# Reordered recurrence values loaded in four paced groups, begun at the projection's last product

## The chip, the cores and the metric

The kernel runs on one core of one Trainium2 chip. The metric is the device time of one execution in microseconds (us), taken as the median of several runs. Five engines work in parallel and meet at semaphores: TensorE (PE; its weight loads are listed as PEld), VectorE (DVE), ScalarE (ACT), GpSimd (POOL) and SyncE (SP). SP issues almost all DMA transfers here; 16 DMA engines move the bytes.

## The reference, cut to what matters

One layer of a hybrid model, over 16 meta tokens and 1024 tokens of width 1024: an input projection, three mixers side by side (a diagonal state space, a gated linear recurrence, a differential attention), an output projection, and a mixture of 16 experts. The change lies in the recurrence:

```python
def _gla_chunk(state, q, k, v, log_f):
    c = q.shape[2]
    cum = jnp.cumsum(log_f, axis=2)
    causal = jnp.tril(jnp.ones((c, c), dtype=bool))[None, None, :, :, None]
    rel = cum[:, :, :, None, :] - cum[:, :, None, :, :]
    decay = jnp.where(causal, jnp.exp(jnp.where(causal, rel, 0.0)), 0.0)
    scores = jnp.einsum('bhtd,bhsd,bhtsd->bhts', q, k, decay)
    out = jnp.einsum('bhts,bhsv->bhtv', scores, v) + jnp.einsum('bhtd,bhdv->bhtv', q * jnp.exp(cum), state)
    last = cum[:, :, -1:, :]
    new_state = jnp.exp(last[:, :, 0, :, None]) * state + jnp.einsum('bhsd,bhsv->bhdv', k * jnp.exp(last - cum), v)
    return new_state, out
```

Four heads of 64 channels; v is 1024 x 256 in all; chunks of 64 tokens.

## The kernel before, in words

The kernel runs in stages: projection (0 to about 338 us), recurrence (338 to 422), attention with output projection and router (422 to about 711), experts (to the end). Each engine has its own list of instructions in the order of the code; nothing is scheduled at run time except through semaphores.

**Projection.** 11 sections of columns, each in two halves of 128 columns and three pieces of tokens, give `NJ` jobs. PE multiplies (line 464), counts `proj_done`, ACT copies out (line 403). The jobs of the values are also transposed by PE (line 546, counted by `v_turned`) and copied by ACT (lines 379 to 382, counted by `v_copied`). The recurrence's values v belong to the first six such copies; SP then stores them to the DRAM tensor `v_d` (line 962), well before the projection ends.

**Recurrence.** The decayed scores of a chunk of 64 are built level by level: a chunk is halved six times (levels 5 to 0), and at each level the later half of a block meets the earlier half. "even" and "odd" bring the diagonal and its neighbour. Each of these 8 levels gives a product of 32 keys by 64 queries per chunk (line 1373), and four levels share the 128 partitions of PSUM. So the values must lie in the same order as the keys of the levels: for each level, 32 partitions with the values of its keys. That is the tile `VP[half]`, 128 partitions x 2 groups of levels x 8 chunks x 256 values, one for each half of the sequence. `sp_turned_v` fills it from `v_d`, level by level in the order of `LEVELS`. One level is 32 rows of 8 KB; in `v_d`, one row holds the values of one position in all 8 chunks. Level 5 is one DMA of 32 rows, level 4 two of 16, levels 3 and 2 four of 8 each, level 1 two of 16, levels 0, "even" and "odd" one of 32 each: `NVP` = 16 DMAs and 2 MB (8 x 256 KB) per half. Every DMA adds 16 to `vp_loaded[half]`.

**Order on PE** (`pe_hgrn`): transposes of the decayed keys (lines 1285, 1288), the state updates of the first head pair (`pe_updates`, line 1301), then for j = 0 to 8 `scores(j)` (line 1373) and, one behind, `outputs(j - 1)` (lines 1399 and 1402). The state updates of the second head pair come behind `scores(1)`; they count `u_done` to 2. So the order is scores 0, scores 1, updates 1, outputs 0, scores 2, outputs 1, scores 3, outputs 2, scores 4, and so on. j runs over 2 head pairs x 2 halves x 2 quarters: outputs 0, 1 read `VP[0]`, outputs 2, 3 read `VP[1]`, and the second head pair reads both again. `outputs(0)` waits for all of `vp_loaded[0]`, `outputs(2)` for all of `vp_loaded[1]`. `scores(2)` waits for DVE's level products of the next unit, `scores(j)` from j = 2 also for the masked scores of two before (`p_ready`).

**Order on DVE** (`dve_hgrn`): level steps of a unit (lines 1250 to 1267), states of the first head pair (lines 1201, 1203), masks of the scores (line 1276, counted by `p_ready`), QC (line 1170), states of the second head pair, and so on. ACT does the exponentials of the levels (line 1045) and, after outputs 3, copies and squares the outputs (lines 1084, 1086) before it goes on with levels.

**SP** (`sp_hgrn`): `VP[0]` lies on memory that the split input x of the projection used, so its load waits for `proj_done` = `NJ`; before the change also for `v_turned` = `NV`, the last transpose of the projection's values, which PE does 1.6 us behind its last product. `VP[1]` lies where other data are in use until the second updates, so its load waits for `u_done` 2. Behind both loads SP's next work is the load of `WGLU` (line 992), which waits for scores 5.

Of the kernel before, what the change touches and what calls it, by code (L numbers as in the profile page):

```python
# [110 lines left out]
def build(nc, a, out):  # L111
    ctx = ExitStack()
    with ctx:
        def sem(name):
            return ctx.enter_context(nc.semaphore(name))
# [66 lines left out]
        v_turned, v_copied, akq_loaded = sem("v_turned"), sem("v_copied"), sem("akq_loaded")  # L182
# [16 lines left out]
        NV = len(STAGED) - NR  # L199
# [747 lines left out]
        vp_loaded = [sem("vp_loaded0"), sem("vp_loaded1")]  # L947
# [5 lines left out]


        LEVELS = [5, 4, 3, 2, 1, 0, "even", "odd"]

        def sp_store_v(sp):
            sp.wait_ge(v_copied, 6)
            for half in range(2):
                dst = v_d[512 * half:512 * half + 512].rearrange("(s t c) v -> c s t v", t=4, c=2)  # L960
                for c in range(2):
                    sp.dma_start(dst[c], V[64 * c:64 * c + 64, 1 + 4 * half:5 + 4 * half, 0:256]).then_inc(y_stored, 16)

        def sp_turned_v(sp, half):

            rows_ = v_d[512 * half:512 * half + 512].rearrange("(s c) v -> s c v", c=8)
            for q_, lv in enumerate(LEVELS):
                dst = VP[half][32 * (q_ % 4):32 * (q_ % 4) + 32, q_ // 4]
                if lv in ("even", "odd", 0):
                    sp.dma_start(dst, rows_[int(lv == "odd")::2]).then_inc(vp_loaded[half], 16)  # L970
                    continue
                h = 1 << lv
                if h >= 8:
                    for n in range(32 // h):
                        sp.dma_start(dst[n * h:n * h + h], rows_[2 * h * n:2 * h * n + h]).then_inc(vp_loaded[half], 16)
                else:
                    for i in range(h):
                        sp.dma_start(dst[i::h], rows_[i::2 * h]).then_inc(vp_loaded[half], 16)

        NVP = 3 + 1 + 2 + 4 + 4 + 2  # L980

        def sp_hgrn(sp):
            sp.wait_ge(params_loaded, 64)
            sp.dma_start(GS, a["subln_g"].to_broadcast([P, P])).then_inc(params_loaded, 16)
            sp.wait_ge(proj_done, NJ)
            sp.wait_ge(v_turned, NV)
            sp.wait_ge(y_stored, 32 * S5_T + 64)
            sp_turned_v(sp, 0)
            sp.wait_ge(u_done, 2)
            sp_turned_v(sp, 1)  # L990
            sp.wait_ge(sc_done, 12)
            sp.dma_start(WGLU, a["w_glu"].rearrange("(k p) n -> p k n", p=P)).then_inc(late_loaded, 16)
            sp.wait_ge(y_stored, 32 * S5_T)
            for m in range(2):
                sp.dma_start(YT[:, m], y_d[m * P:(m + 1) * P]).then_inc(y_loaded, 16)
            for i in range(4):
                sp.wait_ge(rope_stored[i], 16 * NR // 4)
            sp.wait_ge(o_done, 12)
            sp.dma_start(AQ, aq_d.rearrange("m p t -> p m t")).then_inc(akq_loaded, 16)
            sp.wait_ge(sc_done, 16)  # L1000
            sp.dma_start(AK, ak_d.rearrange("m p t -> p m t")).then_inc(akq_loaded, 16)
# [349 lines left out]
        def scores(pe, j):  # L1351
# [5 lines left out]
            if j >= 2:  # L1357
                pe.wait_ge(p_ready, 2 * j - 2)
            for q_, lv in enumerate(LEVELS):
                for i in range(2):  # L1360
# [17 lines left out]
        def outputs(pe, j):  # L1378
# [3 lines left out]
            if j == 0:  # L1382
                pe.wait_ge(vp_loaded[0], 16 * NVP)
            if j == 2:
                pe.wait_ge(vp_loaded[1], 16 * NVP)
            if j % 4 == 0:
# [1030 lines left out]
        def sp_rest(sp):  # L2417
            sp_hgrn(sp)
            sp_attention(sp)
            sp_final(sp, sp_experts(sp))  # L2420
# [95 lines left out]
```

## Time and profile before

| what | value |
|---|---|
| median of 3 runs | 1233.31 us (1231.43 to 1236.84) |
| profiled execution: time / span | 1232.14 us / 1230.3 us |
| PE busy | 1091.0 us (89%) |
| PEld busy | 870.2 us (71%) |
| DVE busy | 838.2 us (68%) |
| ACT busy | 626.8 us (51%) |
| POOL busy | 451.9 us (37%) |
| mean granted TensorE clock | 0.962 of full |
| hardware DMA queue: packets, MB, share of 16 engines | 82784, 169.91, 40.4% |
| instruction queue (q8): packets, MB | 44, 0.72 |

The span runs from the first to the last instruction; the device time holds 1.84 us more. Busy shares are means over stages with different limits. The granted clock is 1.0 (2.4 GHz) or 0.5 (1.2 GHz) in each stretch. In lists of instructions, a bracket at the end of a row gives the time for which the engine was idle before it and what ended that; "issue" there means that the engine waited for nothing that the profile shows. The products of lines 464, 1301, 1373, 1399 and 1402 are float32, and the profile lists two matmuls for each one of the recurrence: `scores(j)` has 128 rows, one `pe_updates` 64.

### The profile page before, as it was taken

The page shows a single profiled execution, that of the slowest core. Times are in us where ns is not written, and L with a number is a line of the kernel's source. Part 1 is how long each engine was busy: PE and PEld are TensorE (multiplying, and loading weights), DVE is VectorE, ACT ScalarE, POOL GpSimd, SP SyncE. Part 2 cuts the span into 40 slices and gives each one's busy share as a digit, 9 for nine tenths or more (in the row PEclk, how much of TensorE's full clock was granted, in tenths as well). Part 3 has the DMA queues.
Part 4 walks back from the last instruction along what each step waited for, and adds up shares of the span by engine and source line. Part 5 has one row for each costly group of instructions (what it writes and reads, how often), then busy time and mean ns, then how long its engine had stood idle before and what let it go on. Part 6 is the DMA issues. An engine that isn't in the chain of part 4 may idle for free. (4 is left out here: it accounts for less than half of the span.)

```text
span 1230.3 us, 21721 instructions
## 1 busy us (share of the span) xinstructions
PE 1091.0 (89%) x6998; PEld 870.2 (71%) x6998; DVE 838.2 (68%) x1211; ACT 626.8 (51%) x987; POOL 451.9 (37%) x294
## 2 busy tenths in 40 slices
PE   4899898999978879999999918999999999999994
PEld 4898798989967445555555416878877787878872
DVE  4797847565287345544444187888887889898986
ACT  5522111176332444434333225878676777877863
POOL 1130211131101001111111123777866786977960
PEclk9999999999978979999999959999999999999998
DMA  7216334332053530011111575589899878776443
GB/s 258 89 35 89 105 95 127 99 93 73 16 111 101 199 114 1 28 43 52 45 59 69 195 270 200 178 272 337 279 382 370 286 252 274 252 257 206 115 155 156
DMA packets 89476, 194.95 MB, mean 158 GB/s; under 512 B 9248, under 2 KB 32032, under 8 KB 88752
## 3 DMA queue, kind: packets, MB, share of 16 engines
q1 hardware_dynamic: 82784, 169.91, 40.4%
q0 software_dynamic: 6624, 24.12, 8.3%
q8 instruction: 44, 0.72, 0.2%
q14 instruction: 24, 0.20, 0.0%
HBM read 220.60 MB, written 31.51 MB: 205 GB/s over the span
## 5 line engine op out<-in xcount | busy, mean ns | idle before, releaser
L2175 PE MATMUL ps<-split 128*128 128x512 f32 x1728 | 415.6, 396 | 21.0 <-DVE split L2273 13.2
L2175 PEld LDWEIGHTS ps<-split 128*128 128x128 f32 x1728 | 319.5, 189 | 98.9 <-DVE split L2273 21.0
L2221 ACT CAST split<-weights 128x1024 fp32r (+1 forms) x288 | 298.0, 1052 | 107.8 <-PE ps L2175 90.3
L2273 DVE TENSOR_TENSOR split<-weights,split 128x1024 fp32r<-128x1024 f32 x216 | 303.7, 1460 | 49.9 <-ACT split L2221 48.9
L464 PE MATMUL ps<-xsplit,wsplit 128*128 128x384 f32 (+2 forms) x1440 | 241.7, 326 | 2.5 <-POOL wsplit L236 2.5
L2118 POOL TENSOR_TENSOR split<-weights,split 128x1024 fp32r<-128x1024 f32 x72 | 199.7, 2774 | 106.1 <-ACT split L2221 105.5
L464 PEld LDWEIGHTS ps<-xsplit,wsplit 128*128 128x128 f32 x1440 | 228.4, 191 | 3.7 <-POOL wsplit L236 2.9
L236 POOL TENSOR_TENSOR wsplit<-mem,wsplit 128x1024 fp32r<-128x1024 f32 x22 | 57.1, 2595 | 249.2 <-ACT wsplit L319 249.2
L1753 PE MATMUL ps<-mem 128*128 128x512 f32 x256 | 116.9, 600 | 5.0 <-DVE mem L1584 4.8
L1556 DVE TENSOR_REDUCE sml<-ps 128x1 f32<-128x1040 f32 (+7 forms) x64 | 46.6, 769 | 81.8 <-PE ps L1698 81.8
L1640 ACT COPY mem<-ps 128x512 f32<-128x512 f32 (+3 forms) x48 | 21.5, 481 | 137.3 <-PE ps L1715 88.5
L1504 POOL TENSOR_TENSOR sml<-sml 128x4 f32<-128x4 f32 x8 | 8.1, 1014 | 213.2 <-DVE sml L1577 213.2
L1753 PEld LDWEIGHTS ps<-mem 128*128 128x128 f32 x256 | 46.2, 190 | 54.1 <-issue 53.0
L319 ACT CAST wsplit<-mem 128x1024 fp32r<-128x1024 f32 x22 | 23.2, 1054 | 87.2 <-DMA mem<-in_w_in 87.2
L2145 POOL DMA_INDIRECT h_d<-par,sml x22 | 53.0, 2409 | 3.4 <-issue 2.8
L1612 ACT ACTIVATE mem<-ps,sml 128x1040 f32<-128x1040 f32 (+7 forms) x64 | 47.0, 735 | 0.0
L1721 PE MATMUL ps<-mem 128*128 128x128 f32 x288 | 39.3, 282 | 7.3 <-ACT mem L1640 7.3
L1698 PE MATMUL ps<-mem 64*128 64x400 f32 (+6 forms) x224 | 44.2, 511 | 0.0
L1721 PEld LDWEIGHTS ps<-mem 128*128 128x128 f32 x288 | 34.7, 191 | 13.3 <-ACT mem L1640 12.6
L2105 POOL DMA_INDIRECT con<-xn_d,sml x24 | 34.8, 1449 | 19.4 <-POOL sml L2102 19.4
L403 ACT COPY mem<-ps 128x384 f32<-128x384 f32 (+2 forms) x48 | 20.4, 450 | 40.2 <-PE ps L464 31.7
L1570 DVE SCALAR_TENSOR_TENSOR mem<-mem,sml 128x1040 f32<-128x1040 f32 (+7 forms) x32 | 34.3, 1073 | 1.1
(417 smaller groups left out, 1394.5 us busy)
## 6 DMA issues: line engine op xcount, KB each, us to landing
weights<-in_w_down SPq DMA_DIRECT2D x26, 2048.0 KB, 15.8
weights<-in_w_gate SPq DMA_DIRECT2D x50, 1024.0 KB
weights<-in_w_up SPq DMA_DIRECT2D x50, 1024.0 KB
mem<-in_w_in SPq DMA_DIRECT2D x22, 512.0 KB, 4.3
mem<-in_x SPq DMA_DIRECT2D x10, 512.0 KB, 3.6
mem<-in_w_out SPq DMA_DIRECT2D x1, 4096.0 KB, 12.9
h_d<-mem SPq DMA_DIRECT2D x8, 512.0 KB, 2.6
xn_d<-mem SPq DMA_DIRECT2D x8, 512.0 KB, 2.6
```

Source lines behind the costliest of these rows:

```text
L236: nc.gpsimd.tensor_tensor(WLO[i], RAW[i], WHI[i].bitcast(F32), ALU.subtract).then_inc(wlo_ready, 1)
L464: mm = nc.tensor.matmul(ps[:, n % 6, 0:hi - lo], w[slot_of(h)][:, k % 4, P * m:P * m + P], x[:, k, lo:hi], start=(k == 0 and p_ == 0), sto ...
L1556: nc.vector.tensor_reduce(NMX[:, 2 * (n % 2) + c:2 * (n % 2) + c + 1], logits(c)[:, KEY0:KEY0 + keys_of(n)], AX.X, ALU.max, negate=True).t ...
L1612: f(PR_[n % 2][:, c, 0:nk], logits(c)[:, KEY0:KEY0 + nk], ACT.Exp, bias=NMX[:, o:o + 1], accum_out=SUM[:, o:o + 1]).then_inc(exp_done, 1)
L1698: mm = nc.tensor.matmul(logits(c)[:, s:e], AQ[R, h, P * i:P * i + P], AK[R, h, s - lo:e - lo], start=(e != hi), stop=True, skip_group_chec ...
L1721: nc.tensor.matmul(b[:, 0:P], AT[n % 2][:, k], V[:, 1 + k, vc], start=(k == 0), stop=False)
L1753: mm = nc.tensor.matmul(ps[:, 2 + 3 * h, :], mix(k)[:, P * t:P * t + P], WO[:, k, 512 * h:512 * h + 512], start=(k == 0), stop=(k == KD - 1))
L2118: nc.gpsimd.tensor_tensor(WL[place % RING], raw(kind, k, q), WH[place % RING].bitcast(F32), ALU.subtract).then_inc(wl_pool, 1)
L2145: pool.indirect_dma_start(h1_d, bass.IndirectOffsetOnAxis(ap=sixc[:, 1 - par:2 - par], axis=0), YE, None, compute_op=ALU.add).then_inc(ye_ ...
L2175: mm = nc.tensor.matmul(ps[:, bank + h, :], x, w[place % RING][:, 512 * h:512 * h + 512], start=(k == 0 and p_ == 0), stop=(k == n - 1 and ...
L2221: nc.scalar.copy(WH[place % RING], raw(kind, k, q)).then_inc(wh_ready, 1)
L2273: nc.vector.tensor_tensor(WL[place % RING], raw(kind, k, q), WH[place % RING].bitcast(F32), ALU.subtract).then_inc(wl_dve, 1)
```

## The change

Two things change, both on SP.

1. A table `VP_LOADS` holds the number of DMAs of each level. Ahead of the third, fifth and seventh level SP waits until everything issued so far into this half has landed (`vp_loaded[half]` at 48, 176 and 224). So each half is loaded in four groups of two levels (512 KB each), of 3, 8, 3 and 2 DMAs.
2. The wait for `v_turned` ahead of the first load is gone; the load begins when the projection's last product is done.

```diff
         LEVELS = [5, 4, 3, 2, 1, 0, "even", "odd"]
+        VP_LOADS = [1, 2, 4, 4, 2, 1, 1, 1]
...
             rows_ = v_d[512 * half:512 * half + 512].rearrange("(s c) v -> s c v", c=8)
+            issued = 0
             for q_, lv in enumerate(LEVELS):
                 dst = VP[half][32 * (q_ % 4):32 * (q_ % 4) + 32, q_ // 4]
+                if q_ and q_ % 2 == 0:
+                    sp.wait_ge(vp_loaded[half], 16 * issued)
+                issued += VP_LOADS[q_]
                 if lv in ("even", "odd", 0):
...
-        NVP = 3 + 1 + 2 + 4 + 4 + 2
+        NVP = sum(VP_LOADS)
...
             sp.wait_ge(proj_done, NJ)
-            sp.wait_ge(v_turned, NV)
             sp.wait_ge(y_stored, 32 * S5_T + 64)
             sp_turned_v(sp, 0)
```

The order of SP's instructions at the first load, before. L984 is the DMA ahead of it; in each row stand the tile written and the source, the shape, the semaphores waited for and a count where rows repeat:

```order
L984 DMA sml<-in_subln_g 128x128 [waits params_loaded]
L975 DMA mem<-v_d 32x2048 [waits y_stored,v_turned,proj_done]
L975 DMA mem<-v_d 16x2048 x2
L975 DMA mem<-v_d 8x2048 x4
L978 DMA mem<-v_d 8x2048 x4
L978 DMA mem<-v_d 16x2048 x2
L970 DMA mem<-v_d 32x2048 x3
L975 DMA mem<-v_d 32x2048 [waits u_done]
```

And after the change (the same statements are lines 989, 980, 983 and 975 now), the same place, up to the first DMA of the second load:

```order
L989 DMA sml<-in_subln_g 128x128 [waits params_loaded]
L980 DMA mem<-v_d 32x2048 [waits y_stored,proj_done]
L980 DMA mem<-v_d 16x2048 x2
L980 DMA mem<-v_d 8x2048 [waits vp_loaded0]
L980 DMA mem<-v_d 8x2048 x3
L983 DMA mem<-v_d 8x2048 x4
L983 DMA mem<-v_d 16x2048 [waits vp_loaded0]
L983 DMA mem<-v_d 16x2048
L975 DMA mem<-v_d 32x2048
L975 DMA mem<-v_d 32x2048 [waits vp_loaded0]
L975 DMA mem<-v_d 32x2048
L980 DMA mem<-v_d 32x2048 [waits u_done]
```

No DMA has moved against another; three waits for the load's own landings stand between them, and `v_turned` is gone from the first. The second load gets the same three waits, for `vp_loaded1`.

The instructions of PE are the same in both, in the same order. This is where it uses the loads (before's lines; 1301 is the updates, 1399 and 1402 the outputs, 1373 the scores), from scores 1 to the head of outputs 0:

```order
L1373 MATMUL ps<-mem 32x64 [waits ke_done,qe_done]
L1373 MATMUL ps<-mem 32x64 x63
L1301 MATMUL ps<-mem 64x64 [waits state_ready,kt_copied]
L1301 MATMUL ps<-mem 64x64 x31
L1399 MATMUL ps<-mem 64x64 [waits qc_ready,p_ready,state_ready,vp_loaded0]
L1399 MATMUL ps<-mem 64x64
L1402 MATMUL ps<-mem 64x64 x4
```

The last L1301 counts `u_done` to 2, which releases the second load on SP; the first L1399 is where the first load is waited for.

## Rows read from the trace of the kernel before

**Rows 1.** Waits of the engines, 336 to 380 us: us in total, times, longest us

```profile
PE ps L1373 <- issue: 7.4, 2, 6.3
DVE mem L1201 <- PE ps L1301: 3.1, 2, 1.7
PE ps L1399 <- DMA mem<-v_d: 2.6, 1, 2.6
```

**Rows 2.** Timeline of PE, 335 to 395 us: start, us, instruction, idle before

```profile
335.76 0.70 PE L464 MATMUL ps<-xsplit,wsplit 128*128 128x384 f32 x3
...
337.52 0.52 PE L546 MATMUL ps<-con,mem 128*128 128x128 f32 x3 [0.41 <-ACT mem L380]
...
340.71 2.05 PE L1301 MATMUL ps<-mem 16*64 16x64 f32 x64
342.70 1.61 PE L1373 MATMUL ps<-mem 64*32 64x64 f32 x77
345.45 2.36 PE L1373 MATMUL ps<-mem 64*32 64x64 f32 x127 [1.14 <-issue]
354.12 1.96 PE L1373 MATMUL ps<-mem 64*32 64x64 f32 x52 [6.31 <-issue]
356.01 3.19 PE L1301 MATMUL ps<-mem 16*64 16x64 f32 x58
...
363.17 3.83 PE L1373 MATMUL ps<-mem 64*32 64x64 f32 x128
...
369.51 2.46 PE L1373 MATMUL ps<-mem 64*32 64x64 f32 x128
374.53 0.33 PE L1399 MATMUL ps<-mem 64*64 64x64 f32 x4 [2.57 <-DMA mem<-v_d]
...
377.35 3.62 PE L1373 MATMUL ps<-mem 64*32 64x64 f32 x128
...
394.01 0.37 PE L1402 MATMUL ps<-mem 128*64 128x64 f32 x1 [1.58 <-issue]
```

**Rows 3.** Timeline of SP's DMA issues, both loads

```profile
338.12 2.67 SPq L975 DMA_DIRECT2D mem<-v_d  x7
340.83 3.89 SPq L978 DMA_DIRECT2D mem<-v_d  x6
344.76 1.51 SPq L970 DMA_DIRECT2D mem<-v_d  x3
359.56 3.52 SPq L975 DMA_DIRECT2D mem<-v_d  x7
```

**Rows 4.** DMA queues, 347.8 to 351.2 us, then 351.2 to 354.1: packets, MB, share

```profile
q1 hardware_dynamic: 113, 0.52, 85.5%
...
q8 instruction: 1, 0.02, 2.8%
```

**Rows 5.** DMA share in 40 slices of 0.5 us, 338 to 358 us

```profile
DMA  0098999191735949789899885473551000100000
```

**Rows 6.** DMA issues, 335 to 400 us: KB each, median us to landing

```profile
mem<-y_d SPq DMA_DIRECT2D x2, 512.0 KB, 4.8
mem<-in_w_glu SPq DMA_DIRECT2D x1, 512.0 KB, 3.5
```

**Rows 7.** Timeline of DVE, 342 to 386 us

```profile
356.86 1.29 DVE L1276 TENSOR_TENSOR mem<-ps,con 128x512 f32<-128x512 f32 x2
359.57 0.23 DVE L1201 COPY mem<-ps 128x64 f32<-128x64 f32 x1 [1.41 <-PE ps L1301]
...
368.15 1.27 DVE L1276 TENSOR_TENSOR mem<-ps,con 128x512 f32<-128x512 f32 x2
...
380.99 1.29 DVE L1276 TENSOR_TENSOR mem<-ps,con 128x512 f32<-128x512 f32 x2 [2.99 <-PE ps L1373]
```

**Rows 8.** Windows: busy us (count) of PE, PEld, DVE, ACT, POOL; clock, DMA share, GB/s

```profile
352.80:366.50 13.70, 12.38 (x280) 11.15 (x283) 11.76 (x37) 2.59 (x5) 0.00 (x0) 0.50 0.34 66
...
376.80:380.20 3.40, 3.40 (x107) 3.28 (x110) 1.20 (x4) 0.00 (x0) 0.00 (x0) 0.50 0.00 0
```

## The prediction, made before the changed kernel had run

> **What bounds the kernel now.** I read the page first: PE is busy 89% of the span, so what costs time in a stage is what makes PE wait. The change touches two loads that SP issues at 338.12 and 359.56 [rows 3], so the waits between 336 and 380 us come next [rows 1]. PE loses 7.4 us there in two stops inside the scores, marked "issue", and 2.6 us at the outputs for the second load. DVE's 3.1 us are waits for the updates on PE. The timeline of PE [rows 2] gives the places: 77 matmuls, a stop of 1.14 us, 127 matmuls, a stop of 6.31 us until 354.12, then no pause until scores 3 end at 369.51 + 2.46 = 371.97, then 2.57 us of waiting for the second load.
>
> What is the stop of 6.31 us? The matmuls behind it belong to the same scores(1), whose inputs were ready when it began; nothing that the profile shows was waited for. What the DMA rows show: from 347.8 to 351.2 the hardware queue has 113 packets and no instruction packet moves; one moves between 351.2 and 354.1 [rows 4], and PE goes on at 354.12. The load keeps the DMA engines at 0.8 or more through most of 346 to 350 and dies away at about 353.5 [rows 5]. So the stop looks like a piece of PE's own program that arrived late because the load stood ahead of it. A similar stop with no such load in flight took 1.58 us (before 394.01, [rows 2]); that is about what a piece of program costs here without competition.
>
> **The chain that sets the time.** scores(1), updates(1) and then `u_done` start the second load at 359.56; it lands 15.0 us later (374.53) and PE has waited 2.57 us for it. From there PE works almost without pause to the end of the stage, so what outputs(2) gains is gained by the kernel. Two more limits stand close: DVE's masks, and TensorE's clock.
>
> **Step 1, the start.** The last product ends at 335.76 + 0.70 = 336.46, the last transpose at 338.04 [rows 2]. The first load begins at about 336.5 instead of 338.12: 1.6 us earlier. Worth nothing by itself: outputs(0) came behind the updates, at about 359 [rows 2], after the load's last packets at about 355 [rows 5]. Nothing else queues on SP behind it that anyone wants early.
>
> **Step 2, the length of a paced load.** The issues cost the same: 2.67 + 3.89 + 1.51 = 8.1 us [rows 3]. New are four tails, from a group's last issue to its landing and SP's waking, where there was one. The nearest rows: a single DMA of 512 KB lands 3.5 us after its issue began, two take 4.8 [rows 6]; the load's own first packets show within 1 us of its start (third slice, [rows 5]). A group moves 512 KB, part of it during its own issues. Lower end 1.5 us a tail, 8.1 + 6.0 = 14.1 us; upper end 3.1 (3.5 less 0.4 of issue), 8.1 + 12.4 = 20.5 us. The unpaced load took about 17 us the first time and 15.0 the second, with 8.5 and about 5 us of backlog behind the last issue, so an unpaced load was also far from its issue time. I take 2.2 us a tail, near the middle: 17 us. The first load then lands at 353.5.
>
> **Step 3, the stop in scores(1).** Ends: it stays at 6.31, or is 0. With at most one group in flight, and pauses in which nothing is, the program packet meets a short queue. I take the 1.6 us of the row with idle DMA engines: PE resumes at 347.81 + 1.6 = 349.4, 4.7 us earlier. The stop of 1.14 us stays.
>
> **Step 4, `u_done`.** Behind the stop came 52 matmuls and the updates, until 359.5: 5.4 us, all at clock 0.50 [rows 8], which had fallen 5 us into PE's stop. With a short stop I expect the full clock: 52/128 of 2.46 is 1.0 us, and the first updates took 2.05 [rows 2]: 349.4 + 3.1 = 352.5. So the second load starts at about 352.6, 7.0 us earlier (4.7 if the clock falls anyway). SP is free: group 4 of the first load was issued by about 351.3.
>
> **Step 5, the second load.** 352.6 + 17 = 369.6 against 374.5: 4.9 us earlier, although it takes 2.0 longer. The ends of step 2 make this 366.7 to 373.1.
>
> **Step 6, who is next.** outputs(0) finds the first load landed at 353.5, a new wait of about 1 us that costs nothing, because scores(2) needs DVE's levels, done at 356.86, anyway. DVE itself moves by only 1.41 us: that is what it waited for the updates [rows 7]. Its masks of scores(2) were done at 369.4, now 368.0; ready for outputs(2) at 369.6. Its next masks (380.99) waited 2.99 us for PE, so their floor is 380.99 - 2.99 - 1.41 = 376.6; PE ends scores(4) at 369.6 + 2.8 (374.53 to 377.35, outputs(2)) + 2.5 to 3.6 = 374.9 to 376.0. DVE is then just the later one, by under 1.7 us, and most of this is taken up by outputs(3), which follows scores(4) on PE without it. I charge 0.2. A gain above about 5 us at this place would run into that floor.
>
> **Step 7, the clock.** After a stop of 6.31 us the granted clock was 0.50 (1.2 instead of 2.4 GHz) for 13.7 us, after one of 2.57 for 3.4 us [rows 8]. At 0.50 a scores(j) takes 3.83 us instead of 2.46 [rows 2]: 0.36 us lost per us of low clock. Before, the stretch behind the second load cost 3.4 x 0.36 = 1.2 us, and the 13.7 us ahead of it cost more, part of it on the chain (step 4). Now PE ends scores(3) earlier: from outputs(0) at 353.5 to scores(2) at 357, outputs(1), scores(3), it is 364.6 at full clock and 369.7 at half. So it idles 0 to 5 us before 369.6. I take 3 us and 8 us of low clock behind it: 2.9 us, 1.7 more than before.
>
> **Sum.** -4.9 + 0.2 + 1.7 = -3.0 us. On the profiled execution, 1232.14 - 3.0 = 1229.1. That one lies 1.2 below the median of 1233.31, inside its runs; on the median the same difference gives 1230.3, and I predict 1230.
>
> **What a page says against it.** The stop before 354.12 coincides with a single late instruction packet [rows 4]. The Trainium skill ("Runtime: NRT & Kernel Launch", Instruction fetch mechanics) says that the next page of a program is fetched while the present one runs and that crossing a page is mostly hidden; "DMA: Bandwidth & Descriptors" (Queues, rings and completion order) says that a DMA engine takes turns between its queues. By both, an unpaced load could hold up one packet only briefly, the stop would be something else, and pacing would not shorten it; that is rival B below, whose time comes from rows. The trace speaks against it: PE did stop 6.31 us, with the packet moving only when the load thinned out.
>
> **Rivals.**
>
> A. *More than forecast.* The stop goes and the idle before outputs(2) stays near 2.6 us, so the clock behaves as before or better, and the load is at its short end (14 to 15 us). outputs(2) at 367.5 is 7 us earlier, DVE's floor takes back about 1, one low stretch less gives 1.2: -7, or 1226. For it: half the length of the unpaced load was backlog. Against: the floor of DVE. 20%.
>
> B. *The stop is not the load's.* It stays at 6.31 and `u_done` at 359.5; the paced load of 17 us lands 376.6, 2.0 later; PE idles 4.7 us instead of 2.57, with some 1.5 us more of low clock: +3.5, or 1236.8. For it: no row names what PE waited for, and a stop of 1.14 us came when the load was just beginning. 15%.
>
> C. *Pacing takes the place of the stop.* Place: the second load, by its four tails. At 20.5 us, begun at 352.6, it lands at 373.1; PE has idled 4 to 8 us, and 13.7 us of low clock cost 4.9 instead of 1.2: -1.4 + 3.7 = +2.3. If the stop shortens only by 3 us, `u_done` comes at about 356.5, the load lands at 377.0, +2.5 + 3.7 = +6.2, or 1239.5; with the whole stop it is +9.7. It decides from the point at which the load takes longer than 15.0 us plus what `u_done` has gained. For it: eight small DMAs in group 2, whose issue alone is over 4 us, and no packet moves in three gaps. Against: the unpaced load was held back by itself. 13%, of which most ends above 1239.
>
> The forecast (a gain of 0.5 to 6 us) has 52%. 0.5% of this kernel, 6.2 us, is about what a measurement can tell from no change. Faster by more than that needs A and a little more than its middle, or a second gain in the clock: 21%. Slower by more is C with part of the stop left: 10%. Within: 69%. The range of 8 in 10 runs from A's end (1225) to between B and C (1238).
>
> **What would show it.** In the changed profile: first issue at about 336.5; PE's stop after the 127 matmuls at 1 to 2.5 us, an instruction packet moving in a gap between groups; SP with three waits for DMA in each load; second load begun at 352 to 354; PE waiting for it at outputs(2), longer than 2.57 us, until 368 to 371. Step 3 is wrong if the stop stays over 4 us; step 2 if a paced load takes under 14 or over 20 us; step 6 if DVE, not the DMA, ends the wait; step 7 if the clock before 394 is 0.50 for under 4 or over 12 us. Everything outside 336 to 400 us should only move as a whole; a difference that arises elsewhere refutes the sum, not only a term.

## The result and the profile after: 0.5% slower

| | before | after |
|---|---|---|
| median (runs) | 1231.28 us (20) | 1238.49 us (20) |
| ratio, 95% interval | | 1.0054 [1.0034, 1.0074] |
| profiled span | 1230.3 us | 1239.1 us |
| stage: end of the last product (line 464) to the first product of the attention | 86.0 us | 93.2 us |
| stops of PE inside scores 0 and 1 | 1.14 + 6.31 us | 3.20 us |
| first load, first issue to PE going on | | 22.8 us |
| second load, first issue to PE going on | 15.0 us | 23.6 us |
| start of outputs(2), counted from the end of the last product | 38.1 us | 42.7 us |

I had forecast a gain of 3 us. The kernel lost 7.2 us by the medians, and the stage lost 7.2 us by the two profiles (93.15 - 85.99); that the two agree so closely is in part luck, because the stage itself varies by about 3 us between profiles of one kernel (see the experiments). The other 1.6 us between the two spans lie outside it: 0.7 ahead of the stage and 1.0 behind. What lies ahead varies without cause in this change: in the fourteen profiles of this study the last product ends between 333.9 and 340.4 us. I therefore count from that end below.

SP's issues after the change, in the form of [rows 3] (start, us from the first issue to the end of the last, count):

```profile
337.14 6.79 SPq L980 DMA_DIRECT2D mem<-v_d  x7
343.98 7.78 SPq L983 DMA_DIRECT2D mem<-v_d  x6
351.80 4.34 SPq L975 DMA_DIRECT2D mem<-v_d  x3
356.19 8.48 SPq L980 DMA_DIRECT2D mem<-v_d  x7
364.71 6.28 SPq L983 DMA_DIRECT2D mem<-v_d  x6
371.04 5.09 SPq L975 DMA_DIRECT2D mem<-v_d  x3
```

The first load begins at once behind the last product (337.12). Its 16 issues now take until 356.14, where 8.1 us had been enough. What SP waited for in between (us in total, times, longest):

```profile
SPq L980 <- DMA mem<-v_d: 10.0, 2, 5.8
SPq L975 <- DMA mem<-v_d: 6.6, 2, 3.7
SPq L983 <- DMA mem<-v_d: 6.4, 2, 3.9
```

Six waits, 23.0 us together, 3.8 each on average; behind each load's last group stands a fourth tail (356.14 to 359.98, and 376.13 to 379.83). 3.8 is a mean: the waits of the first load took 4.2, 3.9 and 2.9 us, those of the second 5.8, 2.5 and 3.7. PE after the change (compare [rows 2]):

```profile
343.36 3.65 PE L1377 MATMUL ps<-mem 64*32 64x64 f32 x204
350.21 1.67 PE L1377 MATMUL ps<-mem 64*32 64x64 f32 x52 [3.20 <-issue]
351.80 3.51 PE L1305 MATMUL ps<-mem 16*64 16x64 f32 x64
359.98 0.48 PE L1403 MATMUL ps<-mem 64*64 64x64 f32 x4 [4.67 <-DMA mem<-v_d]
...
370.56 2.46 PE L1377 MATMUL ps<-mem 64*32 64x64 f32 x128
379.83 0.48 PE L1403 MATMUL ps<-mem 64*64 64x64 f32 x4 [6.80 <-DMA mem<-v_d]
...
383.96 4.15 PE L1377 MATMUL ps<-mem 64*32 64x64 f32 x128
388.04 0.39 PE L1403 MATMUL ps<-mem 64*64 64x64 f32 x4
...
412.00 8.80 PE L1351 MATMUL ps<-mem 128*128 128x512 f32 x16 [1.67 <-ACT mem L1077]
```

The reader is to see two things. The stops in the scores have gone from 7.45 us to 3.20, as hoped. And PE now waits for both loads, 4.67 and 6.80 us, where it had waited 2.57 for one. Behind the stop, from 350.7, and again behind the second wait the matmuls are at half clock (scores(4) take 4.15 us at 383.96; the two windows follow, columns as in [rows 8]):

```profile
350.70:367.70 17.00, 12.33 (x272) 10.92 (x262) 16.15 (x44) 5.24 (x8) 0.00 (x0) 0.50 0.54 115
378.00:388.20 10.20, 8.37 (x179) 7.26 (x180) 0.10 (x2) 0.00 (x0) 0.00 (x0) 0.50 0.04 9
```

What a tail is made of shows in the DMA share of the first one, 40 slices of 0.105 us from 338.5 (the end of group 1's last issue) to 342.7 (the first issue of group 2); the slices count a packet where it begins, and packets of under 512 B hardly show:

```profile
DMA  4219959906979996000500000000000000050000
```

The group's last data packet begins at 340.5. Behind it only 17 packets of under 512 B of this load begin, the last at 341.5 (and one program packet at 342.2); SP's next issue comes at 342.63. So for 2.1 us none of the load's data packets begins: the last packets end, the landing is reported, SP wakes. This is the longest such stretch. In six others it is 0.8 to 1.9 us (the first load's last tail is left out, as the second load's data lie over it); the rest of each tail is data still on its way. The Trainium skill gives a transfer issued from GpSimd ("DMA: Bandwidth & Descriptors", Anatomy of one DMA — SWDGE (gpsimd) path) a fixed part of about 2 us, most of it the confirmation that the last byte has landed, independent of size. The transfers here are issued by SP, and the trace shows 0.8 to 2.1 us behind the last data packet; the measurement decides.

### The profile page after: what moved, and what is told of

Its sections match the earlier page's. It is cut to its first block and busy times, and to the rows that moved or that the text cites. A ratio compares the mean times of both kernels' runs of the same rounds, so it can differ in the third digit from the quotient of the medians.

```text
span 1239.1 us, 21721 instructions
## 1 busy us (share of the span) xinstructions
PE 1097.6 (89%) x6998; PEld 874.7 (71%) x6998; DVE 834.9 (67%) x1211; ACT 627.7 (51%) x987; POOL 450.4 (36%) x294
## 5 line engine op out<-in xcount | busy, mean ns | idle before, releaser
L464 PE MATMUL ps<-xsplit,wsplit 128*128 128x384 f32 (+2 forms) x1440 | 245.3, 329 | 3.5 <-POOL wsplit L236 3.5
L464 PEld LDWEIGHTS ps<-xsplit,wsplit 128*128 128x128 f32 x1440 | 231.8, 193 | 4.6 <-POOL wsplit L236 3.8
L319 ACT CAST wsplit<-mem 128x1024 fp32r<-128x1024 f32 x22 | 23.2, 1054 | 81.5 <-DMA mem<-in_w_in 81.5
L403 ACT COPY mem<-ps 128x384 f32<-128x384 f32 (+2 forms) x48 | 20.5, 450 | 43.7 <-PE ps L464 37.9
## 6 DMA issues: line engine op xcount, KB each, us to landing
weights<-in_w_down SPq DMA_DIRECT2D x26, 2048.0 KB, 17.8
```

Of the source, the lines that this page charges most:

```text
L464: mm = nc.tensor.matmul(ps[:, n % 6, 0:hi - lo], w[slot_of(h)][:, k % 4, P * m:P * m + P], x[:, k, lo:hi], start=(k == 0 and p_ == 0), sto ...
```

## Experiments

The stage and outputs(2) are from each kernel's profile, counted from the end of the last product; "stops" are those inside scores 0 and 1; the loads run from the first issue to PE going on, where PE waited for it. Ratios are against the kernel before; each kernel has one profile, which need not be a typical run. Theory T, formed on the two traces: the early start is harmless, the pacing of the first load shortens the stop but gives it back, and the pacing of the second load makes the loss, since every group costs a landing tail. The rivals are named where they are tested.

| kernel | first load begins at | groups, first / second load | stops | first load | second load | outputs(2) | stage | ratio, 95% interval |
|---|---|---|---|---|---|---|---|---|
| before | v_turned | 1 / 1 | 7.45 | | 15.0 | 38.1 | 86.0 | |
| after | product | 4 / 4 | 3.20 | 22.8 | 23.6 | 42.7 | 93.2 | 1.0054 [1.0034, 1.0074] |
| early_only | product | 1 / 1 | 6.9 | | 15.2 | 37.7 | 85.8 | 0.9991 [0.9964, 1.0018] |
| paced_only | v_turned | 4 / 4 | 4.1 | 23.4 | 23.2 | 44.6 | 93.9 | 1.0079 [1.0050, 1.0107] |
| paced_first | product | 4 / 1 | 3.0 | 23.3 | | 36.4 | 82.9 | 1.0021 [1.0001, 1.0041] |
| paced_first_b (the same) | product | 4 / 1 | 2.7 | 22.6 | | 36.0 | 85.9 | 1.0007 [0.9980, 1.0034] |
| paced_second | product | 1 / 4 | 6.85 | | 21.3 | 43.6 | 92.7 | 1.0058 [1.0029, 1.0087] |
| two_groups | product | 2 / 2 | 1.7 | 18.7 | 18.2 | 33.3 | 79.1 | 0.9971 [0.9944, 0.9998] |
| two_groups_b (the same) | product | 2 / 2 | 1.6 | 17.8 | 17.8 | 32.7 | 82.6 | 0.9983 [0.9960, 1.0007] |
| first_two | product | 2 / 1 | 1.6 | 18.7 | | 31.0 | 80.4 | 0.9990 [0.9969, 1.0012] |
| two_in_flight | product | 4 / 4, overlapped | 5.2 | | 15.2 | 35.8 | 83.7 | 0.9996 [0.9968, 1.0023] |
| load0_late | scores(1) | 1 / 1 | 1.3 | 17.5 | | 43.2 | 89.8 | one run |
| filled | product | 4 / 4 | 2.9 | 24.0 | | 48.9 | 96.9 | 1.0107 [1.0077, 1.0138] |
| filled7 | product | 4 / 4 | 3.0 | 22.9 | | 42.4 | 89.8 | 1.0047 [1.0020, 1.0075] |

**Which of the two parts costs.** Undo the pacing (early_only):

```diff
             sp.wait_ge(proj_done, NJ)
-            sp.wait_ge(v_turned, NV)
```

> The first load begins at the last product, and neither load is paced. Stage length is measured from the end of the last product (line 464) to the first product of the attention (line 1693): 86.0 us before, 93.2 after the change. Theory T (the loss is the second load, lengthened from 15.0 to 23.6 us by four landing tails of 3.7 us each): without pacing there is no loss; the first load begins 1.6 us earlier, the stop inside scores(1) ends 0 to 1.6 us earlier and so does everything behind it: stage 84.5 to 86.5 us, time ratio 0.997 to 1.001. Rival S (the early start is at fault, by traffic beside the last transposes and beside the program packets): stage 89 us or more, ratio above 1.003.

Measured: stage 85.8, ratio 0.9991. The early start is harmless and, alone, nearly worthless: the stop stayed at 6.30 us and `u_done` came only about 0.6 us earlier. Rival S has fallen. The other half, paced_only, is the changed kernel with

```diff
+            sp.wait_ge(v_turned, NV)
             sp.wait_ge(y_stored, 32 * S5_T + 64)
```

> Both loads paced in four groups, first load held for v_turned as before. Theory T: as the changed kernel or up to 1.6 us worse, because the first load lands 1.6 us later and SP is free later for the second: stage 93 to 95 us, ratio 1.005 to 1.009. Rival S: near before, stage 86 to 88 us.

Measured: 93.9 and 1.0079; the whole loss, and a little more, as T expects.

**Which load.** In `sp_turned_v`, for the first load alone:

```diff
-                if q_ and q_ % 2 == 0:
+                if half == 0 and q_ and q_ % 2 == 0:
```

> Early start; the first load paced, the second not. Theory T: the second load begins at about 356 us, as in the changed kernel, and takes 15 to 17 us instead of 23.6, so outputs(2) start at 371 to 373 (374.5 before, 379.8 after); with 1 to 2 us of extra low clock for the wait at outputs(0), stage 83 to 87 us, ratio 0.997 to 1.001. Rival L (the first load, which PE now waits 4.7 us for at outputs(0), is what costs): stage stays above 90 us.

> The kernel paced_first again: its first profile had a stage of 82.9 us (3 shorter than before) while its median was 0.2% above the kernel before, and that profiled run was the fastest of its ten. If the stage varies from run to run (the length of the stop, the stretches of low clock), this profile shows 84 to 90 us. If the stage is again 83 us, the time beyond it lies outside the stage.

The two profiles gave 82.9 and 85.9, so the stage does vary from run to run. The start of outputs(2) repeats (36.4 and 36.0); the difference lies behind it, in other stretches of half clock. The gated products (line 1351), for one, took 7.11 us in the first profile and 8.80 in the second:

```profile
401.36 7.11 PE L1351 MATMUL ps<-mem 128*128 128x512 f32 x16 [1.76 <-ACT mem L1077]
406.17 8.80 PE L1351 MATMUL ps<-mem 128*128 128x512 f32 x16 [1.67 <-ACT mem L1077]
```

So a difference of 3 us between two stages proves little by itself. The medians, 1.0021 and 1.0007, say "no gain" and do not separate from each other; the first lies above T's range. Either way the loss is gone with the second load's pacing. What the first load's pacing takes out of the stop (4 us), PE gives back at outputs(0), where it waited 5.11 us in both profiles. And with `half == 1` instead:

> Early start; the first load not paced, the second paced in four groups. Theory T: the stop of about 6.3 us stays, u_done as before, and the second load takes 23 to 24 us instead of 15.0: outputs(2) 8 to 9 us later than with neither paced, and the longer idle adds 1 to 4 us of low clock: stage (end of the last product to first product of the attention; 86.0 us before, 85.8 early start alone) 94 to 98 us, ratio 1.007 to 1.011; the worst of all. Rival L (the first load's pacing is what costs): stage 86 to 88.

Measured: 92.7 and 1.0058. The load took 21.3 us, not 23 to 24: on its own it does not share the DMA engines with the last group of the first load, as it does after the change, where the second load begins (356.19) just behind that group's last issue (356.14). SP's wait ahead of its second group is 3.0 us here and 5.8 after the change. PE, in this kernel:

```profile
353.60 1.96 PE L1377 MATMUL ps<-mem 64*32 64x64 f32 x52 [6.85 <-issue]
...
380.32 0.48 PE L1403 MATMUL ps<-mem 64*64 64x64 f32 x4 [8.62 <-DMA mem<-v_d]
```

Against early_only the stage is 6.9 us longer by this edit alone. T stands; rival L has fallen. That it is "the worst of all" did not hold: it equals the changed kernel within the intervals.

**Is it the number of tails?** One wait instead of three in each load, 11 and 5 DMAs:

```diff
-                if q_ and q_ % 2 == 0:
+                if q_ == 4:
```

> As the changed kernel, but two groups of 1 MB (11 and 5 DMAs) instead of four of 512 KB, so one wait in each load instead of three. If every group costs a landing tail of its own (3.7 us each measured after the change, 14.6 in a load of 22.8), a load of two groups takes 8.1 + 2 tails of 4 to 5.5 = 16 to 19 us, outputs(2) come at 373 to 377, stage 86 to 90 us, ratio 0.999 to 1.004. Rival Q (the eight small DMAs of group 2 are slow, however grouped): the load stays above 20 us and the stage above 91.

```profile
337.52 2.68 SPq L980 DMA_DIRECT2D mem<-v_d  x7
340.25 8.65 SPq L983 DMA_DIRECT2D mem<-v_d  x6
348.94 1.51 SPq L975 DMA_DIRECT2D mem<-v_d  x3
```

```profile
345.65 2.36 PE L1377 MATMUL ps<-mem 64*32 64x64 f32 x127 [0.30 <-issue]
349.38 1.18 PE L1377 MATMUL ps<-mem 64*32 64x64 f32 x52 [1.36 <-issue]
356.19 0.48 PE L1403 MATMUL ps<-mem 64*64 64x64 f32 x4 [3.65 <-DMA mem<-v_d]
...
366.85 2.46 PE L1377 MATMUL ps<-mem 64*32 64x64 f32 x128
370.81 0.33 PE L1403 MATMUL ps<-mem 64*64 64x64 f32 x4 [1.50 <-DMA mem<-v_d]
```

The loads took 18.7 and 18.2 us, which is the issues (8.1) and two tails, of 5.3 us each in the first load and 5.1 in the second on average; rival Q has fallen. The tail behind 1 MB is longer than the one behind 512 KB, so half the tails saved 4 to 5 us of a load and not half of its 15. The stop did not grow with the larger groups, it fell to 0.30 + 1.36, less than with four: `u_done` came 15.0 us after the last product (23.1 before, 18.2 after the change), at full clock. The stage is 6.9 us shorter than before, more than T's range, as is the ratio. A second measurement:

> The kernel two_groups again, for its interval and a second profile: stage 78 to 83 us (79.1 in its first profile; 86.0 before), a load of 18 to 19 us, ratio 0.995 to 0.998 with an upper bound below 1.

Stage 82.6, in its range, outputs(2) at 32.7 (33.3 in the first profile), but the upper bound of the ratio is 1.0007. The two medians agree on 0.2 to 0.3% faster; one interval excludes no change and the other just doesn't. It is the best version of this study, and its gain is probable rather than shown.

**Tails covered by the next group.** The groups count on two semaphores in turn, and each is issued when the one before the last has landed:

```diff
+                k = q_ // 2 % 2
+                if q_ in (4, 6):
+                    sp.wait_ge(vp_loaded[half][k], 16 * (k + sum(VP_LOADS[q_ - 4:q_ - 2])))
```

> Early start; four groups, but each is issued when the group before the last has landed (two semaphores in turn), so that the DMA engines always have the next group's work. Theory T: the tails are covered by the next group's transfers, so a load takes 15 to 18 us, near the unpaced one, with a stop in scores(1) of 3 to 6 us: stage 84 to 88 us. If the tails are a limit of throughput and not of latency, a load takes 20 us or more and the stage is above 90.

The second load takes 15.2 us, as if unpaced: the tails are latency, not lost throughput. SP waited for landings only 5.5 us in both loads together, 23.0 after the change, so this kernel is also hardly paced. But the stop is back at 5.20 us. Two groups in flight hold up PE's program nearly as much as four.

**Is the stop the load's?** The first load, unpaced, behind scores(1):

```diff
             sp.wait_ge(y_stored, 32 * S5_T + 64)
+            sp.wait_ge(sc_done, 4)
             sp_turned_v(sp, 0)
```

> The first load, unpaced, is held until scores(1) are done (about 350 us instead of 338), so that nothing is loaded while PE is in scores 0 and 1. If the stop of 6.31 us in scores(1) comes from the load's traffic ahead of PE's program packet, the two stops there (1.14 and 6.31) shrink to 3 us or less together, as the one with idle DMA engines (1.58). If it is not the load's, they stay at 6 us or more. In both cases outputs(0) wait until about 365 for the first load, and the second load comes later too: time longer by 8 to 15 us.

```profile
344.95 1.61 PE L1374 MATMUL ps<-mem 64*32 64x64 f32 x77
346.78 2.36 PE L1374 MATMUL ps<-mem 64*32 64x64 f32 x127 [0.21 <-issue]
350.24 1.18 PE L1374 MATMUL ps<-mem 64*32 64x64 f32 x52 [1.09 <-issue]
...
369.07 0.48 PE L1400 MATMUL ps<-mem 64*64 64x64 f32 x4 [15.67 <-DMA mem<-v_d]
```

The pauses stand at the same two places, behind 77 and behind 127 matmuls more, but last 0.21 and 1.09 us instead of 1.14 and 6.31 [rows 2]. So some 1.3 us come without the load's traffic and 6.1 us with it.

How the traffic reaches PE shows in the queue of instruction packets, as in [rows 4]. Here is load0_late from 345 to 350.3, the only packet of any kind in this window; its slices of 0.13 us put it at 347.8:

```profile
DMA  0000000000000000000004000000000000000000
q8 instruction: 1, 0.02, 1.2%
```

In each of the fourteen profiles one such packet begins 2.4 to 3.1 us before PE goes on behind the 127 matmuls, and the later it begins, the longer PE stands (us, counted from the end of the last product):

| first load | profiles | packet begins | PE goes on |
|---|---|---|---|
| behind scores(1) | load0_late | 9.1 | 11.5 |
| two groups | two_groups, two_groups_b, first_two | 9.0 to 9.4 | 11.7 to 11.9 |
| four groups | after, paced_first, paced_first_b, filled, filled7 | 10.2 to 10.6 | 12.8 to 13.1 |
| four groups, behind v_turned | paced_only | 11.2 | 14.3 |
| four groups, overlapped | two_in_flight | 12.3 | 15.2 |
| one group | before, early_only, paced_second | 14.0 to 14.8 | 16.9 to 17.7 |

The profile does not name the engine for which the packet is, but fourteen stops that end at nearly the same distance behind it leave little doubt that it holds PE's program.

load0_late's single run took 1238.5 us, with the stage 3.8 us longer than before; I had expected 8 to 15.

**What the low clock costs.** Unused matmuls in PE's wait for the second load of the changed kernel:

```diff
             if j == 2:
+                pe.wait_ge(p_ready, 6)
+                for _ in range(7):
+                    nc.tensor.matmul(ps[:, 0, :], ident, KP[:, 0, 0:512], start=True, stop=True)
                 pe.wait_ge(vp_loaded[1], 16 * NVP)
```

A first attempt had 14 of them:

> The changed kernel, with 14 matmuls of 128x128 by 128x512 (results unused) in PE's wait for the second load, after scores(3). They take about 6.2 us of the 6.8 us of idle there. Theory K (of the 7.2 us lost, 2 to 3.5 come from TensorE's low clock after that idle): the clock stays at 1.0 behind outputs(2), scores(4) take 2.5 instead of 4.2 us, stage 89 to 91.5 us instead of 93.2, ratio 0.002 to 0.003 below the changed kernel's. If the clock counts for nothing because the masks and levels on DVE are as late, or because the added matmuls delay outputs(2), the stage stays at 93 or more.

They took 12.3 us where I had reckoned with 6.2, and what I had named as the way to fail came about: outputs(2) were late, stage 96.9, ratio 1.0107 [1.0077, 1.0138]. Its time tells nothing of the clock, but its rows do: the clock stayed at 1.0 behind the added matmuls, and scores(4) took 2.46 us. With 7:

> The changed kernel with 7 unused matmuls of 128x128 by 128x512 in PE's wait for the second load; the 14 of the kernel filled took 12.3 us, twice the hole, so 7 take 6.1 of the 6.8 us. Theory K: outputs(2) come no later than after the change, the clock stays at 1.0 behind them, scores(4) take 2.5 instead of 4.2 us: stage 89 to 91.5 us (93.2 after the change), ratio to the kernel before 1.002 to 1.005. If the clock behind the wait counts for nothing, stage 93 or more.

```profile
376.54 6.28 PE L1391 MATMUL ps<-con 128*128 128x512 f32 x14
382.75 0.33 PE L1406 MATMUL ps<-mem 64*64 64x64 f32 x4
...
385.32 2.46 PE L1377 MATMUL ps<-mem 64*32 64x64 f32 x128
387.71 0.33 PE L1406 MATMUL ps<-mem 64*64 64x64 f32 x4
```

And where the kernel before starts outputs(3), which follow scores(4):

```profile
380.89 0.33 PE L1399 MATMUL ps<-mem 64*64 64x64 f32 x4
```

Outputs(2) start 42.4 us after the last product, nearly as after the change (42.7). From there to the start of outputs(3) PE takes 4.96 us at full clock; after the change it was 8.21 (379.83 to 388.04), before it 6.36 (374.53 to 380.89). So the low clock behind the wait costs the changed kernel 3.25 us, but the kernel before paid 1.4 of them too, and the change's part is 1.85. From outputs(2) to the end of the stage it is 47.5 us against 50.4 after the change. The medians (ratio 1.0047 against 1.0054) do not confirm it; their intervals are wider than the effect.

**The second load unpaced, with two groups in the first:**

```diff
-                if q_ and q_ % 2 == 0:
+                if half == 0 and q_ == 4:
```

> Early start; two groups in the first load, the second load not paced. If the second load gains by being unpaced (15 to 17 us instead of 18.2), outputs(2) come 1 to 3 us earlier than with two groups in both, where they still waited 1.50 us for it; the masks and levels on DVE then limit, so the stage is 78 to 80 us and the ratio within 0.001 of two_groups_b. If PE's program packets are held up by the second load's traffic, stops of 2 us or more appear between 355 and 370 us and the stage is above 82.

Stage 80.4, just above the range. Outputs(2) did come earlier, at 31.0 (33.3 and 32.7 with two groups in both), but PE then waited 1.60 us ahead of scores(4) for DVE's levels. The ratio, 0.9990, is within 0.001 of two_groups_b. What the shorter load brings does not show in the time; those 1.60 us are the part of it that DVE keeps.

## Why the prediction was wrong, by its own steps

The forecast was a gain of 3.0 us; measured were +7.2. Up to outputs(2) it was -4.9 against +4.64 (42.71 - 38.07), and its terms make up the 9.5 us between them. (My start, 1233.31, was the median of three runs, 2.0 us above that of the twenty; the forecast of the difference does not hang on it.)

- **Step 1** (1.6 us earlier, worth nothing): right. early_only shows both, 0.9991.
- **Step 2 failed**, a load of 17 us, and with it step 5. The four tails of 2.2 us each were 3.8 on average, and even my upper end, 3.1, was short. I had taken them from the landing of a single DMA [rows 6] and from the first packets of the load, and set the value near the middle. But a group is several DMAs, whose data are still on their way when the last issue ends (1.6 to 4.0 us in the seven tails looked at), and then 0.8 to 2.1 us come on top in which none of the load's data packets begins. I had also put at nothing that the second load would meet the last group of the first: its first wait took 5.8 us. The paced second load was 23.6 us, 6.6 more than forecast; without that overlap, in paced_second, it was 21.3, so about 4.3 of the 6.6 are the tails and 2.3 the overlap. The 6.6 are about two thirds of the whole error of 10.2.
- **Step 3** (the stop falls to 1.6 us, 1.14 stay; together 2.7): right in kind, and nearly in size by luck, 3.20: the long stop was twice my 1.6, and the short one, which was to stay, was gone. load0_late and the instruction packets show that the cause was the right one. The rule of the Trainium skill that I weighed against it ("Runtime: NRT & Kernel Launch", Instruction fetch mechanics: crossing a page is mostly hidden) comes near to what this program shows when no transfers compete, pauses of 0.21 and 1.09 us, and not under this load, 1.14 and 6.31; the measurement decides.
- **Step 4** (`u_done` 7.0 us earlier, at full clock; 4.7 if the clock falls): the clock fell, at 350.7, and it was 4.9. A further 0.8 us went because SP was still issuing the first load's last group, at 356.14, which I had put at 351.3: step 2's error once more. Together the second load began 2.9 us later than forecast, and 2.9 + 6.6 is the 9.5.
- **Step 6** (DVE's floor, 0.2 us): did not come into play after the change. In first_two DVE held PE for 1.60 us, by its levels and not by the masks that the step named.
- **Step 7** (3 us of idle, 8 of low clock, 1.7 us): the idle was 6.80 us and the low clock 10.2, and at this place they cost 1.85 us more than before (8.21 against 6.36), near the forecast. A second stretch of low clock at 412, where the gated products took 8.80 us instead of 7.11, cost 1.7 more. paced_first shows both values in its two profiles, so it is open whether this part belongs to the change. From outputs(2) to the end the stage lost 2.5 us (50.44 against 47.92), so its other parts gave back 1.0.

What happened was rival C: I had given it 13% and written its point down, a load longer than 15.0 us plus what its start has gained. The start had gained 4.0 (356.19 - 337.12 = 19.07 against 359.56 - 336.46 = 23.10), so the point was 19.0, and at 23.6 the load overshot it by 4.6. C's time for a stop that shortens by 3 us, +6.2, comes near the +7.2 by other terms: it had a load of 20.5 us and a start gained of 3.0. Both ends of step 2 should have been put into the sum: at 20.5 us, inside my own bounds, nothing of the gain was left.

## What to carry to other kernels

A wait for landing between two groups of transfers costs a whole latency, here 2.5 to 5.8 us, 3.8 on average, for groups of 512 KB, and it has to be multiplied by the number of groups and held against the time the load has before someone needs it. Pacing helped here only while it was coarse: one wait per load took the stop away and probably gained 0.2 to 0.3%, three lost 0.5%. And before a stall of "issue" is paid for elsewhere, ask where its gain is spent: the first load's pacing saved 4 us of stop that PE then waited at outputs(0).

## What I had not expected of the hardware

The stop did not grow with the amount in flight: with one group of 1 MB at a time PE's stops were 1.7 us, with one group of 512 KB at a time 3.20, and with two groups of 512 KB in flight 5.20. Where the gap falls seems to matter more. With two groups the instruction packet begins as early as with no load; it falls into SP's wait, 4.0 us behind the last issue ahead of it (342.9 to 346.9 in two_groups). With four groups it begins about 1.2 us later and only 0.8 us behind an issue (346.7 to 347.4 after the change). In paced_only the gaps stand 1.6 us later against PE, and the stops are 0.81 and 3.28 us. No kernel moved the gap of the two groups, so this stays open. And a queue that is paced by landings begins no data packet in the last 0.8 to 2.1 us of each tail.
